# Renumbered convolution channels, a moved final norm and a reordered ScalarE queue in a two-layer streaming encoder

## What was changed

The 512 convolution channels are numbered so that partition `c` and group `g` of a block are channel `4c + g` instead of `32g + c`; the taps, the bias and the LayerNorm vectors are packed to match. A regrouping that took 16 transfers of 32 partitions per half takes 4 of 128 rows, both ways. On the way back they wait for the swish of all four groups. The final norm of a pass's first half moves behind the last residual, and in state passes ScalarE's decays are queued later. The read of the gating by phases keeps its stride.

```diff
@@ ScalarE, state pass
                         heads(logs, m, 0, 0, 1)
+                        heads(values, m, 1, 0, 1)
                         heads(decays, m, 0, 0, 1)
                         heads(logs, m, 1, 0, 1)
-                        heads(values, m, 1, 0, 1)
-                        heads(decays, m, 1, 0, 1)
                         for u in range(2, 4):
                             heads(gates, m, u, 0, 1)
+                            heads(decays, m, u - 1, 0, 1)
                             heads(logs, m, u, 0, 1)
...
                             if u == 3:
                                 squares0(m + 1, 1)
-                            heads(decays, m, u, 0, 1)
-                            if u == 2:
+                                heads(decays, m, u, 0, 1)
+                            else:
                                 squares0(m + 1, 0)
@@ VectorE, down projection of the feed-forward
-                        if p == 8:
-                            if l:
-                                norm((m, "fin", 0, 0), hT, hT, G_FIN)
-                            else:
-                                norm((m, "mix", 1, 0), hT, hn, G_MIX(1))
+                        if p == 8 and not l:
+                            norm((m, "mix", 1, 0), hT, hn, G_MIX(1))
+                    if l:
+                        norm((m, "fin", 0, 0), hT, hT, G_FIN)
@@ SyncE
-                    for g in range(4):
-                        for p in range(4):
-                            sp.dma_start(out=dst[32 * p:32 * p + 32, g], in_=src[32 * g:32 * g + 32, p]).then_inc(a4_in[s].h, a4_in[s].mark(m, by=16))
+                    for p in range(4):
+                        sp.dma_start(out=dst[32 * p:32 * p + 32].rearrange("c g j t -> c g (j t)"), in_=src[:, p].rearrange("c j t -> c (j t)")).then_inc(a4_in[s].h, a4_in[s].mark(m, by=16))
...
-                    for g in range(4):
-                        w.wait_ge(ca_a, m, s, g)
-                        for p in range(4):
-                            sp.dma_start(out=dst[32 * g:32 * g + 32, p], in_=src[32 * p:32 * p + 32, g]).then_inc(ct_in[s].h, ct_in[s].mark(m, by=16))
+                    w.wait_ge(ca_a, m, s, 3)
+                    for p in range(4):
+                        sp.dma_start(out=dst[:, p].rearrange("c j t -> c (j t)"), in_=src[32 * p:32 * p + 32].rearrange("c g j t -> c g (j t)")).then_inc(ct_in[s].h, ct_in[s].mark(m, by=16))
```

More of the change, by code:

```diff
@@ L1564, in _pack_params @@
     for i, name in enumerate(("cp_dw_b", "cp_ln_g", "cp_ln_b")):
-        v = np.asarray(inp[name][0], np.float32).reshape(4, 4, 32)
-        par[:, 72 + 16 * i:88 + 16 * i] = np.tile(v.transpose(2, 1, 0).reshape(32, 16), (4, 1))
+        v = np.asarray(inp[name][0], np.float32).reshape(4, 32, 4)
+        par[:, 72 + 16 * i:88 + 16 * i] = np.tile(v.transpose(1, 2, 0).reshape(32, 16), (4, 1))
     return par
 def _taps(dw):
-    w = np.asarray(dw, np.float32).reshape(31, 4, 4, 32)
+    w = np.asarray(dw, np.float32).reshape(31, 4, 32, 4)
     out = np.zeros((4, 32, 4, 4, 9, 4), np.float32)
@@ L1579, in _taps @@
                 if 0 <= lag <= 30:
-                    out[p, :, :, :, d, q] = w[30 - lag].transpose(2, 1, 0)
+                    out[p, :, :, :, d, q] = w[30 - lag].transpose(1, 2, 0)
     return out.reshape(128, 16 * 36)
```

## The computation

```python
def conv_pool_mixer(h, w_in, dw_w, dw_b, ln_g, ln_b, pool_w, pool_scale, w_out):
    z = h @ w_in
    a = z[..., :D_CONV] * jax.nn.sigmoid(z[..., D_CONV:2 * D_CONV])
    a = lax.conv_general_dilated(a, dw_w[:, None, :], window_strides=(1,), padding=[(30, 0)],
        feature_group_count=D_CONV, ...) + dw_b          # width 31, one filter per channel
    a = jax.nn.silu(layernorm(a, ln_g, ln_b))            # over the 512 channels
    ...                                                  # p: pooled groups of z's last 512 columns
    return jnp.concatenate([a, p], axis=-1) @ w_out

def reference(x, ...):                                   # x: (4, 4096, 1024), two layers
    for layer in range(DEPTH):
        h = h + (hgrn2_mixer(hn, ...) if layer % 2 else conv_pool_mixer(hn, ...))
        h = h + swiglu_ffn(rmsnorm(h, norm_ffn_g[layer]), w1, w3, w2)
    return rmsnorm(h, final_g)
```

## The kernel as it stood

| | before |
|---|---|
| median of 3 runs | 2255.37 us |
| profiled execution: time, span | 2254.42 us, 2252.9 us |
| TensorE matmul busy | 2047.2 us (91%) |
| VectorE, ScalarE busy | 887.2 us, 879.6 us (39% each) |
| spans, even cores 0, 2, 4, 6 | 2251.0, 2250.8, 2248.6, 2252.1 us |
| spans, odd cores 1, 3, 5, 7 | 2246.6, 2249.7, 2252.9, 2247.4 us |

### One profiled run, no edit

One profiled execution on the slowest core, in us unless ns is written; L12 is line 12 of the kernel. 1 busy time (PEld: TensorE's weight loads), 2 busy tenths in 40 slices (PEclk: granted clock), 3 DMA queues, 4 the chain that ended last, 5 costly groups with the idle time before them and its releaser, 6 DMA issues.

```text
span 2252.9 us, 41482 instructions; the slowest of 8 cores (2246.6 to 2252.9 us)
## 1 busy us (share of the span) xinstructions
PE 2047.2 (91%) x15304; PEld 1309.5 (58%) x15304; DVE 887.2 (39%) x1592; ACT 879.6 (39%) x1520; POOL 315.4 (14%) x603
## 2 busy tenths in 40 slices
PE   4999999998999998989999879999899868988896
PEld 1544444655444455645556656767677657877785
DVE  4662112457421127462214553227622453237422
ACT  3461111656311138451114763129622253149421
POOL 1101101110110100102010102112120102121220
PEclk9999999999999999999999999999999989999999
DMA  6637505742572374538347438467494857677584
GB/s 141 168 50 110 92 13 95 195 91 46 74 127 40 53 182 78 103 54 140 55 73 192 82 55 148 87 108 109 67 193 67 181 123 134 124 128 109 88 159 89
DMA packets 123660, 237.76 MB, mean 106 GB/s; under 512 B 16320, under 2 KB 38848, under 8 KB 123456
## 3 DMA queue, kind: packets, MB, share of 16 engines
q0 software_dynamic: 85776, 181.05, 48.6%
q1 hardware_dynamic: 35200, 46.75, 6.4%
q10 hardware_dynamic: 2480, 7.21, 0.9%
HBM read 397.80 MB, written 9.44 MB: 181 GB/s over the span
## 4 chain that ended last, share of the span: by engine, by line
PE 67%; ACT 11%; DVE 9%; issue 6%; DMA 4%; SPq 2%; DVEq 0%; ACTq 0%; POOLq 0%
PE ps L386 63%; DVE hn L1033 2%; DMA w<-ffn_w 2%; PE ps L373 1%; DVE hT L1046 1%; SPq L1478 1%; ACT cs L823 1%; PE ps L463 1%; DVE tA L1128 1%; DVE Cs L1213 1%; SPq L1486 1%; DMA a<-a_st 1%; ACT sqr L714 1%; ACT L722 1%; DMA taps_f<-taps 1%
## 5 line engine op out<-in xcount | busy, mean ns | idle before, releaser
L386 PE MATMUL ps<-hn,w 128*128 128x256 bf16 (+3 forms) x6464 | 1063.2, 324 | 41.7 <-DVE hn L1033 20.9
L386 PEld LDWEIGHTS ps<-hn,w 128*128 128x128 bf16 x6464 | 633.5, 99 | 455.2 <-issue 80.5
L386 PE MATMUL ps<-h,w 128*128 128x512 bf16 (+3 forms) x2464 | 402.4, 323 | 15.9 <-DMA w<-ffn_w 15.0
L1185 DVE TENSOR_TENSOR h<-ps,tmp 128x512 bf16<-128x512 f32 (+3 forms) x308 | 168.9, 548 | 576.9 <-PE ps L386 558.9
L851 ACT ACTIVATE tmp<-ps 128x512 f32<-128x512 f32 (+3 forms) x308 | 148.2, 483 | 591.2 <-PE ps L386 590.9
L1387 POOL DMA_DIRECT2D w<-ffn_w x364 | 192.4, 529 | 1318.9 <-PE ps L386 1301.0
L386 PEld LDWEIGHTS ps<-h,w 128*128 128x128 bf16 x2464 | 240.9, 98 | 169.9 <-issue 19.8
L714 ACT ACTIVATE sqr<-hT 128x512 bf16<-128x512 f32 (+3 forms) x288 | 144.7, 527 | 482.6 <-DVE hT L1046 465.0
L1046 DVE TENSOR_TENSOR hT<-hT,ps 128x512 f32<-128x512 f32 (+3 forms) x224 | 120.6, 543 | 400.1 <-PE ps L386 400.1
L1033 DVE SCALAR_TENSOR_TENSOR hn<-hT,par_sb,rstd 128x512 bf16<-128x512 f32 (+3 forms) x208 | 118.4, 629 | 43.4 <-ACT rstd L724 43.4
L386 PE MATMUL ps<-w,hn 128*128 128x128 bf16 x2048 | 122.2, 221 | 9.3 <-ACT SNs L883 6.6
(11 more groups left out here) (155 smaller groups left out, 1517.2 us busy)
## 6 DMA issues: line engine op xcount, KB each, us to landing
w<-ffn_w POOLq DMA_DIRECT2D x308, 256.0 KB, 5.7
w<-ffn_w POOLq DMA_DIRECT2D x56, 704.0 KB, 8.5
w<-hg_w_in POOLq DMA_DIRECT2D x112, 256.0 KB, 9.3
w<-cp_w_in POOLq DMA_DIRECT2D x60, 256.0 KB, 9.4
w<-cp_w_out POOLq DMA_DIRECT2D x40, 256.0 KB, 6.6
hT<-xT SPq DMA_DIRECT2D x3, 2048.0 KB, 11.6
cwa<-conv_w SPq DMA_DIRECT2D x9, 576.0 KB, 11.7
cwb<-conv_w SPq DMA_DIRECT2D x9, 576.0 KB, 18.4
```

Of the source, the lines that this page charges most:

```text
L386: ins = pe.matmul(out, lhs(k), rhs(k), start=first and i == 0, stop=last and i == len(ks) - 1)
L1185: dve.tensor_tensor(h1[:, j, cols(m, s)], ps[:, banks.of["up_b", m, l, j, s], 0:n], tmp[:, i % 4, 0:n], ALU.mult).then_inc(f_h1.h, f_h1.ma ...
```

## Measured

The edit hardly moved the run time (-0.21%).

The changed kernel takes 2252.7 us (median of 11 runs; 2256.4 us for the kernel before, measured beside it in 10); the ratio on record is 0.9979 with a 95% interval of 0.9971 to 0.9987. Some executions, of the kernel before and of some of the changed ones, ran at a lower granted clock on one die or both and took longer; all times and ratios here leave them out. The two kinds of core parted.

A forecast was written before the change was run, and what follows sets the result against it. TensorE was taken as the bound, waiting for regrouping transfers that SyncE issues slowly. Core 6 gains 14.2 less about 3, or 11 us, with 1 us lost at the end; yet 2255.4 - 12 = 2243 us was forecast, range 2236 to 2250.

The forecast's parts named there:

- That the transfers' issue set the wait, so that 8.8 us less of it would remove a wait of 7.45 us: Core 6, first half's regrouping on SyncE: issue falls some 8.8 us, exceeding TensorE's 7.45 us idleness before the convolution resumes.
- I took back only 1 to 2 us for landing: Regrouping transfers, each carrying four times as much, should land somewhat later: 1 to 2 us taken back per wait.
- That core 6 would gain 11 us from shorter waits, and the kernel 12: Core 6's two tile waits, 14.2 us less about 3, gain 11 us; the kernel's time was taken as 2255.4 - 12.
- That the end of the program on core 6 would lose 1 us: Last norm begins some 2 us earlier, first store about 1 us later; if stores fill the transfer engines, 1 us lost.
- That the moved norm matters only at the end: The forecast counted the moved norm at the program's end only: last norm some 2 us earlier, first store about 1 us later.
- That the cores with five passes gain as much or more: Core 5, waiting 14.5 us for the tile in three passes, gains as much as core 6, perhaps more in state passes.
- the wait for a sigmoid in the state passes, of which the forecast counted on a part: Core 5's state passes may save part of TensorE's 6.6 us sigmoid wait, since the sigmoid now stands ahead of the decays.
- That the cores with three passes set the end: Cores with three full passes end last, so their 12 us was subtracted from the kernel's 2255.4 us.
- That larger transfers might land so late that the wait stays: Four transfers land late behind weight loads, return transfers add 2 us per pass: about 2260 us; slower had chance 0.04.

## Afterwards

### Why the prediction was wrong

**The main cause.** On the cores with three full passes the regrouped tile was held back by two things, one behind the other: the issue of 16 transfers, and the 1.8 to 2 MB input load that stands ahead of them in SyncE's own queue. The change removed the first, and the second holds the tile back just as long: TensorE waits 17.0 us for it on average, 14.2 before. With the norm and the ScalarE order as changed, taking either away alone leaves most of the wait: four transfers behind the load 17.0 us and 2252.7 us, sixteen with the load moved behind them 13.6 us and 2250.4 us. Taking both away leaves 0.6 us, and the kernel takes 2234.06 us, 1.0% less than before. The moved final norm made the second cause worse: with the norm in its old place the four transfers behind the load left a wait of 8.8 us, and the kernel took 2247.9 us.

**That the transfers' issue set the wait, so that 8.8 us less of it would remove a wait of 7.45 us.** This step failed. The issue shrank as forecast, to about 2.4 us per half (1578.64 to 1581.03), but the landing grew from 5.4 to 16.9 us behind the last issue. I had read the last issue and the landing as a sum of independent terms, and I took back only 1 to 2 us for landing. Some 4 us of the 16.9 passed until the load's last packets had gone, between 1584 and 1585 us; then the rows moved in turns with two other queues. The rows that should have warned me were in the profile of core 6 before: an input load issued 6.6 us ahead of the transfers (at 1580.03) on the same queue, whose like take 10 us to land (KB each, median us):

```profile
1573.46 0.55 SPq L1458 DMA_DIRECT2D hT<-xT  x1
...
hT<-xT SPq DMA_DIRECT2D x2, 1792.0 KB, 10.1
```

**That core 6 would gain 11 us from shorter waits, and the kernel 12.** The 12 was more than the forecast's own terms give: 11, less 1 lost at the end of the program, is 10. Core 6 gained 1.2 us. Its waits for the tile grew by 3.2 us, its last matmuls ended 1.7 us later (2231.08 to 2232.75), and the end of the program gave back 2.9 us.

**That the end of the program on core 6 would lose 1 us.** Wrong in sign: from the last matmuls to the end it took 18.2 us instead of 21.0. The two norms run as one stretch of 9.62 us on VectorE, and it ends 10.3 us behind the last large matmuls where the last norm ended 12.8 us behind them. The first store does start about 1 us later, as forecast (5.6 against 4.7 us behind them), but that didn't cost the end its gain. The norm's part is the smaller one. Averaged over the four even cores, one profiled execution each, this last stretch takes 21.2 us before, 20.4 with the norm and the ScalarE order alone, 19.0 with the regrouping alone and 18.2 with all: some 0.8 us go with the norm and 2.2 with the four transfers. Of these 2.2 us about 2 lie behind the last packets of the stores, which pass 3 to 4 us ahead of the end of the span on core 6 before and 1 to 2 us ahead of it after; what fills that time stays open.

**That the moved norm matters only at the end.** This was missed altogether, and it took about half of the gain. In the passes between, the norm releases the first output store, the store releases the input load, and the load stands ahead of the transfers. Moving the norm behind the last residual put the store 14.9 instead of 20.5 to 20.8 us ahead of the transfers in the third pass of the even cores, and the load 3.7 to 4.9 instead of 5.7 to 6.9 us. With only the renumbering and the four transfers the kernel took 2247.9 us, ratio 0.9959; with the norm and the ScalarE order alone 2255.94 us, ratio 0.9999; with all of it 0.9979. On the even cores, which run no state pass, the first and the last of these differ in the norm alone.

**That the cores with five passes gain as much or more.** Right in the amount: they end 15.5 us earlier on average, 8.2 with the regrouping alone and 5.1 with the norm and the ScalarE order alone. The terms were not as forecast. Two of core 5's three waits for the tile have gone (14.5 to 9.4 us in all), and the one that is left, 9.4 us, ends at 1803.6 us, where the second of its full passes follows the first, the only place of its plan with that order of store, load and transfers; the wait for a sigmoid in the state passes, of which the forecast counted on a part, has gone whole (6.6 us; with the regrouping alone it stays), and the waits for the return transfers fell from 5.5 to 0.4 us, which the forecast had not counted. None of it counts, because the even cores end last.

**That the cores with three passes set the end.** Right, and the reason that the gain of the cores with five passes is not in the time.

**That larger transfers might land so late that the wait stays.** This was the forecast's own way to a slower kernel, with about 2260 us, by the weight loads beside the transfers and by 2 us lost in each pass to the return transfers. Its first half is what happened, though what stood ahead was the input load. The time still fell a little, because the return transfers cost nothing on core 6, where TensorE waits for none of them before or after, and the end of the program was faster.

**Turns.** Once the input load has drained, in the third pass of core 6, SyncE's, ScalarE's and GpSimd's queues moved 361, 361 and 359 packets in 6 us, and the regrouping, with rows of 960 bytes, moved 0.33 MB where the store moved 0.74. The Trainium skill, "DMA: Bandwidth & Descriptors", section "Queues, rings and completion order", says that an engine goes round the queues it has work for, packet by packet, and takes each queue's work in ring order; the equal counts and the load ahead agree with that; how many rows a packet in the page's sense holds, no run here shows. With the store issued later and the load still ahead, the kernel took 2244.63 us and the wait was 9.3 us on average, so sharing turns with the store is the smaller part: 7.7 us of the wait, where moving the load took away 16.4.

### What to carry to other kernels

Before counting the issue time of small transfers as the wait, look at what stands ahead of them in the same queue and when that lands: a wait can have two causes at the same height, and removing one can show little. A bulk load that is not needed soon belongs behind the small transfers that an engine is about to wait for. And a moved instruction is followed through everything it releases, here norm, store, load and transfers, not only at the end of the program.

### What the runs showed of the hardware that was not expected

Busy queues advanced by equal numbers of packets and not of bytes (361, 361 and 359 in 6 us), so short rows beside long ones move slowly: 0.33 MB against 0.74. And a long wait costs more than itself. Mean granted clock of TensorE over the first 4 us behind the 9.90 us wait, and the next 3.7 us, core 6 after (us, busy times and counts of the five engines, clock, DMA share, GB/s):

```profile
1598.20:1602.20 4.00, 3.99 (x56) 4.00 (x57) 0.71 (x2) 0.00 (x0) 0.00 (x0) 0.67 0.48 147
1602.30:1606.00 3.70, 3.55 (x67) 3.21 (x65) 3.35 (x6) 2.00 (x4) 0.00 (x0) 1.00 0.88 331
```

The clock is 0.67 on average there, part of the stretch at 1.2 GHz, and back at 2.4 GHz in the next; behind the wait of 1.60 us, with the load moved, it is

```profile
1578.30:1581.20 2.90, 2.87 (x59) 2.90 (x59) 1.35 (x3) 0.11 (x1) 0.00 (x0) 1.00 1.08 296
```

and the same 54 matmuls take 2.83 instead of 4.07 us, 1.2 us that the idle time itself doesn't show. On the other three even cores the same matmuls of that pass took 4.59 to 5.20 us behind waits of 8.9 to 10.1 us, and 2.83 to 2.84 us with the load moved.
